# The S5 recurrence as real scans on VectorE, with its small transfers spread over SyncE's queue

## The chip, the cores and the metric

The kernel runs on one core of one Trainium2 chip. The metric is the device time of one execution in microseconds (us); less is better.

## The reference, cut to what matters

The reference is one layer of a recurrent decoder for 1024 prompt tokens and 8 x 8 sample tokens of width 1024. What the change touches is the S5 branch, a diagonal complex recurrence over time; what fills most of the time is the PEER mixer, which fetches 128 expert rows of `u` and `v` for every token.

```python
def s5_branch(u, h0_re, h0_im, ...):                 # u: (n, l, 512)
    abr, abi = mag * jnp.cos(li * dt), mag * jnp.sin(li * dt)
    bur, bui = einsum(u, B_re), einsum(u, B_im)      # per group of 16 channels, 64 states
    _, _, hr, hi = lax.associative_scan(_cplx_combine, (ar, ai, bur, bui), axis=1)
    y = einsum(hr, C_re) - einsum(hi, C_im) + d_skip * u
    y = gelu(y); return y * sigmoid(y @ w_glu + b_glu), hr[:, -1], hi[:, -1]

def peer_block(tb):                                  # 128 tokens, 8 heads, 16 experts a head
    idx, g = top_k of product keys
    act = gelu(einsum('thkd,td->thk', u_tab[idx], tb))
    return einsum('thk,thkd->td', g * act, v_tab[idx])
```

## The kernel before

The tokens form nine tiles, which go through in three chunks: tiles 0 to 2 (384 tokens), 3 to 5 (384) and 6, 7 and the sample rows (320). For each chunk there is a *front*: norm, the projections `xa`, `xb` and `gb`, the S5 branch, eight heads of a second recurrence (RG-LRU), gates, `wout`, and PEER's queries and top-k. Chunk 0's front runs alone, as a prologue of about 468 us. Then comes the loop of 1088 *picks*. A pick is one gather of 1 MB by GpSimd (`ring<-in_uv,idxu`, line 1493) into a ring of eight slots; VectorE forms a dot product with it (line 1420), ScalarE a coefficient and a diagonal matrix (lines 912 to 923), and TensorE's products `psC` (line 680) use it up and free the slot. The fronts of chunks 1 and 2 are woven into the picks of the chunk before: TensorE takes their pieces by a credit for each pick and notes in `mark[c, name, j]` the pick at which a piece was placed; the other engines take their steps at a mark plus a fixed number of picks. Every engine works strictly in the order written.

The S5 branch takes eight tokens as a block. Its path: `xaT` goes to DRAM (`su`, line 1528); eight loads of 16 x 32 pieces bring it back regrouped into `uT` (line 1533); TensorE's products `m1` (line 445) form each block's input state, four batches b in two `psF` buffers, and VectorE copies them into `V` (lines 1177 and 1178). GpSimd then runs the complex recurrence from block to block, three operations a block (lines 1462 to 1464), for 48, 48 and 32 blocks; in the loop one block stands between two gathers. TensorE's products `m3` and `cx` (lines 467 and 477) give the outputs, ScalarE the gelu `yg`, eight stores take `yg` to DRAM (`sy`, line 1545), one load brings it back as `yaT` (line 1548) for the `glu` projection.

SyncE issues all plain transfers in order. The weights of the front go into a ring of five blocks (`wr`, line 1516) in the order of `stream(c)`; a load waits until TensorE is through with the block five places ahead (`used`). The S5 transfers stand in the same queue between the weights, so what comes behind them waits with them. `v_ok` counts batches of `V` (TensorE's third and fourth batch wait for it), `chain_ok` the finished recurrence, `yg_ok` batches of outputs.

## Time and profile before

| what | value |
|---|---|
| median of 3 runs | 3741.78 us (3737.51 to 3742.5) |
| the profiled execution | 3733.82 us, its span 3732.0 us |
| prologue, 0 to 468 us | TensorE busy 409.09, VectorE 189.90, 127 GB/s |
| loop, 468 to 3732 us | TensorE 2407.22, VectorE 2313.06, ScalarE 1280.35, GpSimd 1402.18 of 3264, 388 GB/s |
| GpSimd, gathers | 1088, 1275.9 us busy, 1344.9 us idle for a free slot |
| VectorE, dots | 1088, 1317.9 us busy |

Busy time is the time in which an engine executed; a gather's transfer itself shows as moved GB/s. The granted clock (PEclk) is a share of full speed. "A <-B" behind an idle time names what ended it.

### The profile page before, as it was taken

To read this page: it belongs to the slowest core of one execution; us is meant where nothing else is said; L and a number is where in the kernel's file an instruction comes from. 1 tells how busy PE (TensorE), PEld (TensorE's weight loads), DVE (VectorE), ACT (ScalarE), POOL (GpSimd) and SP (SyncE) were. 2 spreads that over 40 slices of the span, in tenths; PEclk is the share of its full clock that TensorE was granted. 3 is DMA by queue.
4 is the path that set the end of the run, shared out by engine and by line. 5 is a ranking of instruction groups with operands and counts; after the bars stand their busy time and mean duration, and the time that the engine had idled before them with its cause. 6 is when DMAs were issued, how large, how long until landed. Compare 5 with 4: busy or idle time off the path is not lost.

```text
span 3732.0 us, 36951 instructions
## 1 busy us (share of the span) xinstructions
PE 2816.3 (75%) x9988; PEld 1225.3 (33%) x9988; DVE 2503.0 (67%) x6218; ACT 1381.3 (37%) x3790; POOL 1455.4 (39%) x1493
## 2 busy tenths in 40 slices
PE   7899776876779988957678688878756666666575
PEld 5565432332334423413334344224311122122121
DVE  7710388668646668977687566579867666667784
ACT  2410123335344433233354444242223444434443
POOL 0500033447534333344275343343444344444442
PEclk9989988988789989988788799889868888898887
DMA  5543299998989999999999999999999999999995
GB/s 171 138 126 119 85 393 394 403 351 319 349 349 418 419 417 415 358 414 419 372 353 370 353 419 419 412 404 420 383 420 420 379 387 388 380 421 421 410 414 218
DMA packets 246572, 1326.57 MB, mean 355 GB/s; under 512 B 53136, under 2 KB 65936, under 8 KB 106320
## 3 DMA queue, kind: packets, MB, share of 16 engines
q0 software_dynamic: 156672, 1140.92, 75.4%
q1 hardware_dynamic: 89696, 183.30, 14.0%
q8 instruction: 83, 1.36, 0.1%
q14 instruction: 121, 0.99, 0.1%
HBM read 1305.87 MB, written 18.25 MB: 355 GB/s over the span
## 4 chain that ended last, share of the span: by engine, by line
DMA 34%; DVE 17%; issue 17%; PE 16%; ACT 5%; SPq 4%; POOL 2%; DVEq 0%; POOLq 0%; ACTq 0%
DMA ring<-in_uv,idxu 31%; PE psC L680 7%; DVE ring L1420 7%; PE psF L365 5%; SPq L1533 2%; SPq L1545 2%; PE psF L561 2%; POOL ring L1493 2%; DVE sih L1257 1%; PE psF L641 1%; DVE srep L1253 1%; DVE sih L1262 1%; ACT dg L923 1%; DMA su<-xaT 1%; ACT coef L916 1%
## 5 line engine op out<-in xcount | busy, mean ns | idle before, releaser
L1493 POOL DMA_INDIRECT ring<-in_uv,idxu x1088 | 1275.9, 1173 | 2079.2 <-PE psC L680 1344.9
L680 PE MATMUL psC<-ring,dg 128*64 128x512 f32 x4352 | 1275.7, 712 | 733.8 <-ACT dg L923 731.1
L1420 DVE CUSTOM_DVE_ANT_0 ring<-ring,xn2c 128x1024 f32<-128x1024 f32 x1088 | 1317.9, 1227 | 704.6 <-DMA ring<-in_uv,idxu 693.8
L680 PEld LDWEIGHTS psC<-ring,dg 128*64 128x64 f32 x4352 | 335.5, 154 | 1505.7 <-issue 1503.2
L912 ACT ACTIVATE act<-dot 128x2 f32<-128x2 f32 x544 | 110.6, 203 | 1586.8 <-DVE dot L1420 1585.2
L365 PE MATMUL psF<-xnT,wr 128*128 128x384 f32 (+1 forms) x1728 | 569.2, 481 | 8.8 <-DVE V L1178 7.1
L365 PEld LDWEIGHTS psF<-xnT,wr 128*128 128x128 f32 x1728 | 324.7, 193 | 283.1 <-issue 100.0
L923 ACT ACTIVATE dg<-fold,coef 128x64 f32<-128x64 f32 x1088 | 320.6, 340 | 30.6 <-PE psC L680 29.6
L916 ACT ACTIVATE coef<-act,gw 128x1 f32<-128x1 f32 x1088 | 261.1, 287 | 17.9
L365 PE MATMUL psF<-xn2T,wr 128*128 128x384 f32 (+1 forms) x768 | 256.4, 479 | 1.2 <-ACT xn2T L832 1.2
L912 ACT ACT_TABLE_LOAD x152 | 195.0, 1283 | 41.4 <-DVE dot L1420 38.9
L365 PEld LDWEIGHTS psF<-xn2T,wr 128*128 128x128 f32 x768 | 140.4, 192 | 114.5 <-issue 44.8
L641 PE MATMUL psF<-wgate,xn3T 128*128 128x512 f32 (+1 forms) x288 | 146.7, 639 | 0.0
L561 PE MATMUL psF<-wr,mgT 128*128 128x512 f32 (+1 forms) x288 | 135.2, 617 | 1.9 <-DVE mgT L1209 1.9
L365 PE MATMUL psF<-yaT,wr 128*128 128x384 f32 (+1 forms) x288 | 101.8, 501 | 36.1 <-DMA yaT<-sy 36.1
L365 PE MATMUL psF<-ybT,wr 128*128 128x384 f32 (+1 forms) x384 | 126.8, 476 | 0.0
L1204 DVE TENSOR_TENSOR sgb<-psF,sgb 128x384 f32<-128x384 f32 (+1 forms) x24 | 12.8, 533 | 119.9 <-PE psF L365 119.7
L890 ACT ACT_TABLE_LOAD x72 | 92.4, 1283 | 1.3
L365 PEld LDWEIGHTS psF<-ybT,wr 128*128 128x128 f32 x384 | 70.6, 190 | 60.7 <-issue 22.7
L1420 DVE DVE_READ_ACCUMULATOR2_ANT dot<- 128x1 f32 x1088 | 89.1, 82 | 0.0
L641 PEld LDWEIGHTS psF<-wgate,xn3T 128*128 128x128 f32 (+1 forms) x288 | 51.2, 196 | 106.4 <-issue 106.4
L365 PEld LDWEIGHTS psF<-yaT,wr 128*128 128x128 f32 x288 | 57.2, 203 | 83.8 <-DMA yaT<-sy 39.7
(250 smaller groups left out, 2428.8 us busy)
## 6 DMA issues: line engine op xcount, KB each, us to landing
wr<-in_w_wq SPq DMA_DIRECT2D x48, 512.0 KB, 7.9
ring<-in_uv,idxu POOLq DMA_INDIRECT x1088, 12.6
wr<-in_w_xb SPq DMA_DIRECT2D x24, 512.0 KB, 7.8
wr<-in_w_gb SPq DMA_DIRECT2D x24, 512.0 KB, 5.7
wr<-w_m SPq DMA_DIRECT2D x24, 512.0 KB, 5.2
wr<-in_w_ga SPq DMA_DIRECT2D x24, 512.0 KB, 7.9
...
```

Of the source, the lines that this page charges most:

```text
L365: ins = nc.tensor.matmul(psF[:, bank, 0:n], w[:, k, :], moving[:, k, 0:n], start=(k == 0), stop=(k == kn - 1))
L561: ins = nc.tensor.matmul(psF[0:rows, 3 * half + i, :], mgT[:, 2 * kk + f, P * i:P * i + rows], w[:, f, :], start=(kk + f == 0), stop=(kk + ...
L641: ins = nc.tensor.matmul(psF[0:rows, 4 + half, :], xn3T[:, f, 0:rows], wgate[:, f, 512 * half:512 * (half + 1)], start=(f == 0), stop=(f = ...
L680: ins = nc.tensor.matmul(psC[TS * half:TS * (half + 1), ab, :], dg[:, G % DIAGS, :], ring[:, G % RING, D + 512 * half:D + 512 * (half + 1) ...
L890: nc.scalar.activation(expt[0:n], top[0:n], ACT.Exp, bias=gate_sum[0:n, 0:1], accum_out=gate_sum[0:n, 1:2])
L912: nc.scalar.activation(act[:, s, 2 * q:2 * q + 2], dot[:, G % TOPK:G % TOPK + 2], ACT.Gelu_apprx_tanh).then_inc(g.act_ok, 1)
L916: nc.scalar.activation(coef[:, s, 2 * q + k:2 * q + k + 1], act[:, s, 2 * q + k:2 * q + k + 1], ACT.Copy, scale=gw[:, s, 2 * q + k:2 * q + ...
L923: nc.scalar.activation(dg[:, (G + k) % DIAGS, :], fold[:], ACT.Copy, scale=coef[:, s, 2 * q + k:2 * q + k + 1]).then_inc(g.diag_ok, 1)
L1420: ins = v.tensor_tensor_reduce(ring[:, G % RING, 0:D], ring[:, G % RING, 0:D], xn2c[:, side_of(G, o), :], 1.0, 0.0, ALU.mult, ALU.add, dot ...
L1493: pool.indirect_dma_start(out=ring[:, G % RING, :], out_offset=None, in_=a["uv"], in_offset=bass.IndirectOffsetOnAxis(ap=idxu[:, u % 2, k: ...
L1533: sp.dma_start(uT[GC * j:GC * (j + 1), :, 0:k.nbt], a["su"].rearrange("(g c) x -> c g x", c=GC)[:, :, j * k.nbt:(j + 1) * k.nbt]).then_inc ...
L1545: sp.dma_start(a["sy"].rearrange("(g c) x -> c g x", c=GC)[:, :, j * k.nbt:(j + 1) * k.nbt], yg[GC * j:GC * (j + 1), :, 0:k.nbt]).then_inc ...
```

## The change

GpSimd's recurrence goes. On VectorE, `rotation()` builds a table once, in the prologue between `skip_taps()` and `recurrence(1)`: the rotations of the states' phase over 48 blocks (in `tmpb`), and their shrinkage in a block, `rho`. The table is written to DRAM (`rot`) and read back as `turn` by chunks 1 and 2. `states()` multiplies each batch of `psF` by the table, which turns the complex recurrence into one of real numbers with the factor `rho`; 32 scans (16 pairs of groups, real and imaginary) run it, and two products and two sums turn it back. The `m1` pieces of chunks 1 and 2 come behind head 3 rather than head 1, and `m3` 14 picks behind `m1` rather than nb + 8. SyncE issues the loads of `uT` in these chunks two at a time between weight blocks, and stores each of the four batches of `yg` by itself, in eight transfers of a quarter's size.

```diff
@@ -85,12 +85,17 @@
     return (G - first_slot(o)) % picks_of(o) // HALF
+def state_head(c):
+    return 2 if c == 0 else 3
 def stream(c):
     early = [("xa", f) for f in range(4)]
     for h in range(KD):
         early += [("xb", h), ("gb", h)]
-        if h == (2 if c == 0 else 1):
+        if h == state_head(c):
             early += [("m1", b) for b in range(4)]
     early += [(n, b) for b in range(4) for n in ("m3", "cx")]
     late = [("ga", 0), ("gp", 0)] + [("glu", m) for m in range(4)] + [("yb", 0), ("ya", 0)]
@@ -433,7 +440,7 @@
             k = PARTS[c]
             yield from till(mark[c, "xa", 3] + 14)
             pe.wait_ge(g.ut_in, 16 * STEP * (c + 1))
-            pe.wait_ge(g.gate_ok, 2 * (KD * c + (2 if c == 0 else 1)))
+            pe.wait_ge(g.gate_ok, 2 * (KD * c + state_head(c)))
             for b in range(4):
                 w = weights(c, "m1", b).rearrange("p (q n) -> p q n", n=P)
                 if b >= 2:
@@ -453,7 +460,7 @@
         def s5_steps(c):
             k = PARTS[c]
-            yield from till(mark[c, "m1", 3] + k.nb + 8)
+            yield from till(mark[c, "m1", 3] + 14)
             pe.wait_ge(g.chain_ok, c + 1)
             pe.wait_ge(g.xb_ok, KD * (c + 1))
             for b in range(4):
@@ -1088,6 +1095,56 @@
             v.tensor_tensor(Ksb[:, :, 0:GC], Ksb[:, :, 0:GC], dk[:], ALU.add).then_inc(g.kd_ok, 1)
+        def rotation():
+            tab = tmpb[:, 0:BLKS * 2 * PAIRS].rearrange("p (b r g) -> p b r g", b=BLKS, r=2)
+            tmp = M1T[:].rearrange("p g r j c -> p (g r j c)")
+            big, small = tmp[:, 0:BLKS * PAIRS].rearrange("p (b g) -> p b g", b=BLKS), tmp[:, BLKS * PAIRS:2 * BLKS * PAIRS]
+            small = small.rearrange("p (b g) -> p b g", b=BLKS)
+            def unit(lo, hi):
+                re, im = tab[:, lo:hi, 0], tab[:, lo:hi, 1]
+                f, e = big[:, 0:hi - lo], small[:, 0:hi - lo]
+                tt(f, re, re, ALU.mult)
+                tt(e, im, im, ALU.mult)
+                tt(f, f, e, ALU.add)
+                own(v.tensor_scalar(f, f, -0.5, 1.5, ALU.mult, ALU.add))
+                tt(re, re, f, ALU.mult)
+                tt(im, im, f, ALU.mult)
+            def times(to, n, at):
+                wr_, wi_ = (tab[:, at:at + 1, i].broadcast_to([P, n, PAIRS]) for i in range(2))
+                f, e = big[:, 0:n], small[:, 0:n]
+                tt(f, tab[:, 0:n, 0], wr_, ALU.mult)
+                tt(e, tab[:, 0:n, 1], wi_, ALU.mult)
+                tt(f, f, e, ALU.subtract)
+                tt(e, tab[:, 0:n, 0], wi_, ALU.mult)
+                tt(tab[:, to:to + n, 1], tab[:, 0:n, 1], wr_, ALU.mult)
+                tt(tab[:, to:to + n, 1], tab[:, to:to + n, 1], e, ALU.add)
+                own(v.tensor_copy(tab[:, to:to + n, 0], f))
+            ve.wait_ge(g.m1_tr, 8)
+            own(v.tensor_copy(tab[:, 0, 0], cs))
+            own(v.tensor_copy(tab[:, 0, 1], sn))
+            unit(0, 1)
+            for _ in range(3):
+                times(1, 1, 0)
+                own(v.tensor_copy(tab[:, 0], tab[:, 1]))
+                unit(0, 1)
+            n = 1
+            while n < BLKS:
+                m = min(n, BLKS - n)
+                times(n, m, n - 1)
+                n += m
+            unit(0, BLKS)
+            own(v.tensor_scalar(t1, mag, 1.0, None, ALU.mult))
+            for _ in range(3):
+                tt(t1, t1, t1, ALU.mult)
+            v.tensor_copy(rho[:], t1).then_inc(g.rot_ok, 1)
+            ve.wait_ge(g.rot_ok, 1)
         def front(c, start):
             k = PARTS[c]
             n = k.n
@@ -1170,13 +1227,72 @@
                 v.tensor_tensor(ybT[:, h, 0:n], ggs[h % 2][:, 0:n], dn[:, 0:n], ALU.mult).then_inc(g.yb_ok, 1)
             def states():
+                tab = tmpb[:, 0:BLKS * 2 * PAIRS].rearrange("p (b r g) -> p b r g", b=BLKS, r=2) if c == 0 else turn
+                if c > 0:
+                    own(v.tensor_copy(V[:, 0], carry[:]))
+                else:
+                    own(v.memset(V[:, 0], 0.0))
+                steps = [(1, k.nb + 1, 0)] if not k.sample else [(1, k.nb, 0), (k.nbt, k.nbt + 1, k.nb - 1)]
                 for b in range(4):
                     yield mark[c, "m1", b] + 3
                     ve.wait_ge(g.used, AT[c, "m1", b] + 1)
+                    if b == 0 and c > 0:
+                        ve.wait_ge(g.rot_in, 16 * c)
                     src = psF[:, 4 + b % 2, 0:8 * k.nbt].rearrange("p (q r n) -> p n r q", q=4, r=2)
-                    own(v.tensor_copy(V[:, 1:k.nb, :, 4 * b:4 * b + 4], src[:, 0:k.nb - 1]))
-                    v.tensor_copy(V[:, k.nbt:k.nbt + 1 + k.nbt - k.nb, :, 4 * b:4 * b + 4],
-                                  src[:, k.nb - 1:k.nbt]).then_inc(g.v_ok, 1)
+                    ps = slice(4 * b, 4 * b + 4)
+                    for lo, hi, at in steps:
+                        w = hi - lo
+                        v.tensor_tensor(V[:, lo:hi, :, ps], src[:, at:at + w],
+                                        tab[:, at:at + w, 0:1, ps].broadcast_to([P, w, 2, 4]), ALU.mult)
+                        ins = v.tensor_tensor(prod[:, at:at + w, :, ps], src[:, at:at + w],
+                                              tab[:, at:at + w, 1:2, ps].broadcast_to([P, w, 2, 4]), ALU.mult)
+                    if k.sample:
+                        ins = v.tensor_copy(V[:, k.nbt + 1:k.nbt + 1 + SB, :, ps], src[:, k.nb:k.nbt])
+                    ins.then_inc(g.v_ok, 1)
+                yield mark[c, "m1", 3] + 5
+                ve.wait_ge(g.v_ok, 4 * (c + 1))
+                for lo, hi, at in steps:
+                    w = hi - lo
+                    v.tensor_tensor(V[:, lo:hi, 0], V[:, lo:hi, 0], prod[:, at:at + w, 1], ALU.add)
+                    ins = v.tensor_tensor(V[:, lo:hi, 1], V[:, lo:hi, 1], prod[:, at:at + w, 0], ALU.subtract)
+                own(ins)
+                own(v.tensor_tensor(cp_u[:], V[:, 0], rho[:].unsqueeze(1).broadcast_to([P, 2, PAIRS]), ALU.mult))
+                own(v.tensor_tensor(V[:, 1], V[:, 1], cp_u[:], ALU.add))
+                w = steps[0][1] - 1
+                for half in range(2):
+                    yield mark[c, "m1", 3] + 6 + half
+                    for p in range(PAIRS):
+                        ins = v.tensor_tensor_scan(V[:, 1:1 + w, half, p], rho[:, p:p + 1].broadcast_to([P, w]),
+                                                   V[:, 1:1 + w, half, p], 0.0, ALU.mult, ALU.add)
+                own(ins)
+                if k.sample:
+                    own(v.tensor_tensor(cp_u[:], V[:, k.nb - 1], rho[:].unsqueeze(1).broadcast_to([P, 2, PAIRS]), ALU.mult))
+                    own(v.tensor_tensor(V[:, k.nbt], V[:, k.nbt], cp_u[:], ALU.add))
+                yield mark[c, "m1", 3] + 8
+                for lo, hi, at in steps:
+                    w = hi - lo
+                    ins = v.tensor_tensor(prod[:, at:at + w], V[:, lo:hi], tab[:, at:at + w, 1:2].broadcast_to([P, w, 2, PAIRS]), ALU.mult)
+                own(ins)
+                yield mark[c, "m1", 3] + 9
+                for lo, hi, at in steps:
+                    w = hi - lo
+                    ins = v.tensor_tensor(V[:, lo:hi], V[:, lo:hi], tab[:, at:at + w, 0:1].broadcast_to([P, w, 2, PAIRS]), ALU.mult)
+                own(ins)
+                for lo, hi, at in steps:
+                    w = hi - lo
+                    v.tensor_tensor(V[:, lo:hi, 0], V[:, lo:hi, 0], prod[:, at:at + w, 1], ALU.subtract)
+                    ins = v.tensor_tensor(V[:, lo:hi, 1], V[:, lo:hi, 1], prod[:, at:at + w, 0], ALU.add)
+                own(ins)
+                if k.sample:
...
+                v.tensor_copy(carry[:], V[:, k.nbt]).then_inc(g.chain_ok, 1)
+                ve.wait_ge(g.chain_ok, c + 1)
             if c == 0:
                 softplus()
             yield from conv(0)
@@ -1187,8 +1303,9 @@
                     yield from conv(h + 1)
                 if c == 0 and h == 1:
                     skip_taps()
+                    rotation()
                 yield from recurrence(h)
-                if h == (1 if c == 0 else 0):
+                if h == state_head(c) - 1:
                     yield from states()
             yield mark[c, "glu", 3] + 4
@@ -1445,48 +1562,15 @@
         pool.wait_ge(g.ident_ok, 1)
         nc.gpsimd.tensor_tensor(fold[:], ident[:, 0:TS], ident[:, TS:P], ALU.add).then_inc(g.fold_ok, 1)
-        def front(c):
...
-        for _ in front(0):
-            pass
         pool.wait_ge(g.cx_out, 128)
+        pool.wait_ge(g.rot_out, 16)
         for p in PARTS:
-            side = Side(front(p.c + 1) if p.c + 1 < NCH else iter(()))
...
                 for h in range(HEADS):
...
-                    if u == p.end * HEADS - 1:
-                        side.rest()
...
-                        side.upto(G)
                         if G >= RING:
                             pool.wait_ge(g.slot_free, G - RING + 1)
                         alone(pool)
@@ -1528,24 +1612,33 @@
             sp.dma_start(a["su"].rearrange("(f p) x -> p f x", p=P)[:, :, 0:k.n], xaT[:, :, 0:k.n]).then_inc(g.su_out, 16)
...
+            if c > 0:
+                yield
             sp.wait_ge(g.su_out, 16 * (c + 1))
+            if c > 0:
+                sp.wait_ge(g.rot_out, 16)
+                sp.dma_start(turn[:, 0:k.nb].rearrange("p b r g -> p (b r g)"),
+                             a["rot"][:, 0:k.nb * 2 * PAIRS]).then_inc(g.rot_in, 16)
             for j in range(STEP):
                 sp.dma_start(uT[GC * j:GC * (j + 1), :, 0:k.nbt],
                              a["su"].rearrange("(g c) x -> c g x", c=GC)[:, :, j * k.nbt:(j + 1) * k.nbt]).then_inc(g.ut_in, 16)
-        def s5_output(c):
+                if c > 0 and j % 2:
+                    yield
+        def s5_output(c, b):
             k = PARTS[c]
-            if k.sample:
+            if k.sample and b == 0:
...
-            sp.wait_ge(g.yg_ok, 4 * (c + 1))
+            sp.wait_ge(g.yg_ok, 4 * c + b + 1)
             for j in range(STEP):
-                sp.dma_start(a["sy"].rearrange("(g c) x -> c g x", c=GC)[:, :, j * k.nbt:(j + 1) * k.nbt],
-                             yg[GC * j:GC * (j + 1), :, 0:k.nbt]).then_inc(g.sy_out, 16)
-            sp.wait_ge(g.sy_out, 16 * STEP * (c + 1))
-            sp.dma_start(yaT[:, :, 0:k.n], a["sy"].rearrange("(f p) x -> p f x", p=P)[:, :, 0:k.n]).then_inc(g.ya_in, 16)
+                sp.dma_start(a["sy"][P * b:P * (b + 1)].rearrange("(g c) x -> c g x", c=GC)[:, :, j * k.nbt:(j + 1) * k.nbt],
+                             yg[GC * j:GC * (j + 1), 8 * b:8 * b + 8, 0:k.nbt]).then_inc(g.sy_out, 16)
+            if b == 3:
+                sp.wait_ge(g.sy_out, 16 * STEP * 4 * (c + 1))
+                sp.dma_start(yaT[:, :, 0:k.n], a["sy"].rearrange("(f p) x -> p f x", p=P)[:, :, 0:k.n]).then_inc(g.ya_in, 16)
         def s5_matrices():
@@ -1589,7 +1682,9 @@
...
                 if AT[c, name, j] == AT[c, "xa", 3] + WRING:
-                    s5_input(c)
+                    shuffle = s5_input(c)
+                if AT[c, "xa", 3] + WRING <= AT[c, name, j] <= AT[c, "m1", 0]:
+                    next(shuffle, None)
                 if c == 0 and (name, j) == ("xb", 1):
...
@@ -1599,8 +1694,12 @@
                     s5_matrices()
                 if c == 0 and (name, j) == ("m3", 0):
                     s5_outputs()
-                if AT[c, name, j] == AT[c, "cx", 3] + WRING:
-                    s5_output(c)
+                if c == 0 and (name, j) == ("m3", 1):
+                    sp.wait_ge(g.rot_ok, 1)
+                    sp.dma_start(a["rot"], tmpb[:, 0:BLKS * 2 * PAIRS]).then_inc(g.rot_out, 16)
+                for b in range(4):
+                    if AT[c, name, j] == AT[c, "cx", b] + WRING:
+                        s5_output(c, b)
```

On VectorE in the prologue, before: from `skip_taps()` (`dk`, `Ksb`) over `recurrence(1)` to the first copies into `V`.

```order
L1085 TENSOR_TENSOR dk<-dbc,ident 16x512
L1088 TENSOR_TENSOR Ksb<-Ksb,dk 16x32x16
L1148 TENSOR_SCALAR dn<-rt 128x384
L1149 RECIPROCAL dn<-dn 128x384
L1150 SCALAR_TENSOR_TENSOR av<-rt,dn 128x384
L1151 TENSOR_TENSOR ig<-ig,xcB 128x384
L1152 TENSOR_TENSOR ig<-ig,dn 128x384
L1156 TENSOR_TENSOR ig<-ig,rt 128x384
L1165 SCALAR_TENSOR_TENSOR dn<-av,ig 128x384
L1166 COPY nlru<-dn 128x1
L1170 TENSOR_TENSOR ybT<-ggB,dn 128x384
L1177 COPY V<-psF 128x94x4
L1178 COPY V<-psF 128x2x4
```

The same place after: the last rows of the rotation table (of its 103 instructions), and the start of `recurrence(1)`.

```order
L964 TENSOR_TENSOR tmpb<-tmpb,M1T 128x16x16
L1125 COPY tmpb<-M1T 128x16x16
L964 TENSOR_TENSOR M1T<-tmpb 128x768 x2
L964 TENSOR_TENSOR M1T<-M1T 128x768
L1111 TENSOR_SCALAR M1T<-M1T 128x768
L964 TENSOR_TENSOR tmpb<-tmpb,M1T 128x48x16 x2
L1141 TENSOR_SCALAR s5s<-s5s 128x16
L964 TENSOR_TENSOR s5s<-s5s 128x16 x3
L1144 COPY rho<-s5s 128x16
L1205 TENSOR_SCALAR dn<-rt 128x384
```

All of the table stands between `Ksb` and `recurrence(1)`, whose first row is `dn<-rt`. Behind the four batches of `V`, after, also on VectorE in the prologue; `prod` is the second product of a batch, and the last row begins `conv(3)`:

```order
L1247 TENSOR_TENSOR prod<-psF,tmpb 128x96x4
L1256 TENSOR_TENSOR V<-V,prod 128x48x16
L1257 TENSOR_TENSOR V<-V,prod 128x48x16
L1259 TENSOR_TENSOR cp_u<-V,rho 128x32
L1260 TENSOR_TENSOR V<-V,cp_u 128x32
L1265 SCALAR_TENSOR_TENSOR V<-rho,V 128x48 x32
L1274 TENSOR_TENSOR prod<-V,tmpb 128x1536
L1279 TENSOR_TENSOR V<-V,tmpb 128x1536
L1283 TENSOR_TENSOR V<-V,prod 128x48x16
L1284 TENSOR_TENSOR V<-V,prod 128x48x16
L1294 COPY carry<-V 128x32
L1179 COPY xpad<-nconv 128x3
```

These rows stand between the last batch and `conv(3)`, where nothing stood before. On SyncE in chunk 1, before, the way in:

```order
L1516 DMA wr<-in_w_xb 128x1024
L1516 DMA wr<-in_w_gb 128x1024
L1528 DMA su<-xaT 128x4x384
L1533 DMA uT<-su 16x32x48 x8
L1516 DMA wr<-w_m 128x1024 x4
L1522 DMA wri<-in_w_ri 128x256
L1516 DMA wr<-in_w_xb 128x1024
```

After:

```order
L1612 DMA su<-xaT 128x4x384
L1600 DMA wr<-in_w_xb 128x1024
L1620 DMA turn<-rot 128x1536
L1623 DMA uT<-su 16x32x48 x2
L1600 DMA wr<-in_w_gb 128x1024
L1606 DMA wri<-in_w_ri 128x256
L1623 DMA uT<-su 16x32x48 x2
L1600 DMA wr<-in_w_xb 128x1024
L1623 DMA uT<-su 16x32x48 x2
L1600 DMA wr<-in_w_gb 128x1024
L1623 DMA uT<-su 16x32x48 x2
L1600 DMA wr<-w_m 128x1024 x4
```

The loads of `uT` are now parted by weight blocks of heads 2 and 3. On SyncE in chunk 1, before, the way out:

```order
L1516 DMA wr<-w_m 128x1024
L1516 DMA wr<-w_cx 128x1024
L1516 DMA wr<-in_w_ga 128x1024
L1516 DMA wr<-in_w_gp 128x1024
L1516 DMA wr<-in_w_glu 128x512 x2
L1545 DMA sy<-yg 16x32x48 x8
L1548 DMA yaT<-sy 128x4x384
L1516 DMA wr<-in_w_glu 128x512 x2
```

After:

```order
L1600 DMA wr<-w_cx 128x1024
L1637 DMA sy<-yg 16x8x48 x8
L1600 DMA wr<-w_m 128x1024
L1600 DMA wr<-w_cx 128x1024
L1637 DMA sy<-yg 16x8x48 x8
L1600 DMA wr<-in_w_ga 128x1024
L1600 DMA wr<-in_w_gp 128x1024
L1637 DMA sy<-yg 16x8x48 x8
L1600 DMA wr<-in_w_glu 128x512 x2
L1637 DMA sy<-yg 16x8x48 x8
L1641 DMA yaT<-sy 128x4x384
L1600 DMA wr<-in_w_glu 128x512 x2
```

The stores now start behind the third `cx` block and stand ahead of `m3` 3, `ga`, and two pairs of `glu`.

## Rows read from the trace of the kernel before

**Rows 1.** Busy time by stretch, us, loop only; the first line names the columns.

```profile
core 0: us, PE busy (x) PEld busy (x) DVE busy (x) ACT busy (x) POOL busy (x), PEclk, DMA share, GB/s
698.00:791.00 93.00, 67.05 (x335) 31.86 (x334) 58.99 (x128) 31.01 (x89) 29.99 (x27) 0.85 0.98 364
791.00:917.00 126.00, 107.96 (x351) 46.80 (x349) 107.99 (x202) 66.38 (x146) 90.06 (x132) 0.93 0.91 336
917.00:967.00 50.00, 20.85 (x57) 5.45 (x56) 36.59 (x76) 22.70 (x54) 35.92 (x55) 0.66 0.83 290
967.00:1036.00 69.00, 56.99 (x314) 33.11 (x316) 41.47 (x85) 29.19 (x82) 31.54 (x32) 0.85 1.00 398
1036.00:1086.00 50.00, 29.89 (x92) 12.69 (x88) 19.82 (x42) 19.23 (x42) 10.67 (x10) 0.73 0.77 288
1086.00:1290.00 204.00, 196.15 (x662) 88.29 (x664) 124.57 (x267) 93.74 (x233) 82.99 (x71) 1.00 1.02 419
1761.00:1826.00 65.00, 40.78 (x146) 18.76 (x142) 48.67 (x115) 21.33 (x69) 20.15 (x18) 0.83 0.98 368
1826.00:2009.00 183.00, 136.46 (x600) 66.92 (x600) 143.43 (x332) 84.94 (x202) 111.05 (x158) 0.86 0.95 358
2009.00:2078.00 69.00, 55.48 (x284) 28.04 (x284) 53.99 (x119) 36.78 (x98) 28.54 (x23) 0.80 1.01 410
2078.00:2127.00 49.00, 27.79 (x98) 13.60 (x100) 23.56 (x47) 19.97 (x43) 12.41 (x12) 0.77 0.80 292
```

**Rows 2.** SyncE in order of time: start, duration, line, transfer, count (chunk 1).

```profile
721.37 38.07 SPq L1533 DMA_DIRECT2D uT<-su  x8
...
1005.67 41.15 SPq L1545 DMA_DIRECT2D sy<-yg  x8
```

**Rows 3.** TensorE in order of time, [idle before <-releaser] in brackets (chunk 1).

```profile
763.89 3.66 PE L445 MATMUL psF<-uT,wr 128*64 128x48 f32 x64 [20.20 <-DMA wr<-w_m]
...
1057.03 9.58 PE L365 MATMUL psF<-yaT,wr 128*128 128x384 f32 x20 [19.53 <-DMA yaT<-sy]
```

**Rows 4.** Groups by line, GpSimd, 917 to 967 us: busy, mean ns, idle before.

```profile
L1493 POOL DMA_INDIRECT ring<-in_uv,idxu x14 | 16.8, 1201 | 11.7 <-POOL V L1464 10.8 <-PE psC L680 0.8
```

**Rows 5.** VectorE in order of time: operations by size, from prologue and chunk 2.

```profile
32.76 0.59 DVE L957 TENSOR_TENSOR s5s<-s5s 128x16 f32<-128x16 f32 x3
...
36.28 0.42 DVE L957 TENSOR_TENSOR bb<-bb,tmpb 128x256 f32<-128x256 f32 x1
...
49.75 2.29 DVE L1065 TENSOR_TENSOR M1T<-M1T,tmpb 128x2048 f32<-128x2048 f32 x1
...
110.86 0.96 DVE L1165 TENSOR_TENSOR_SCAN dn<-av,ig 128x384 f32<-128x384 f32 x1
...
1896.60 0.82 DVE L1165 TENSOR_TENSOR_SCAN dn<-av,ig 128x320 f32<-128x320 f32 x1
```

**Rows 6.** VectorE in order of time, prologue, around the four copies into `V`.

```profile
105.63 0.36 DVE L1148 TENSOR_SCALAR dn<-rt 128x384 f32<-128x384 f32 x1 [2.11 <-ACT rt L760]
...
112.51 0.54 DVE L1177 COPY V<-psF 128x376 f32<-128x376 f32 x1
...
117.69 0.17 DVE L1178 COPY V<-psF 128x8 f32<-128x8 f32 x1
...
123.97 0.48 DVE L1126 TENSOR_SCALAR xcB<-xpad,par 128x384 f32<-128x384 f32 x1 [6.04 <-ACT xpad L736]
```

**Rows 7.** TensorE in order of time, prologue, products of the S5 branch.

```profile
104.95 2.08 PE L445 MATMUL psF<-uT,wr 128*64 128x48 f32 x64 [1.88 <-issue]
113.40 3.66 PE L445 MATMUL psF<-uT,wr 128*64 128x48 f32 x64 [6.38 <-DVE V L1178]
...
180.49 3.65 PE L467 MATMUL psF<-uT,wr 128*128 128x48 f32 x16 [4.26 <-POOL carry L1474]
```

**Rows 8.** Chain that ended last, 470 to 1300 us: start, duration, what.

```profile
1015.74 9.10 SPq L1545
```

**Rows 9.** Page, DMA issues: transfer, queue, count, median us to landing.

```profile
ring<-in_uv,idxu POOLq DMA_INDIRECT x1088, 12.6
```

44 lines of the change are left out of this document (14 added, 30 removed).

## The prediction

> **What bounds the kernel now.** I read the busy table of stretches first, because shares of the whole run mix a prologue with a loop. After 468 us the program is bound by its gathers: where nothing disturbs them, they and the weights move 419 GB/s (the row from 1086) [rows 1]. At that rate a stretch of T us that moved G GB/s has lost T x (1 - G/419). The first front woven into the loop (chunk 1) loses 12.2 us in 698 to 791, 25.0 in 791 to 917, 15.4 in 917 to 967, 3.5 in 967 to 1036 and 15.6 in 1036 to 1086, 71.7 in all; chunk 2 loses 7.9, 26.6, 1.5 and 14.9, 50.9 in all [rows 1]. **So the loop can give back 122.6 us at most**, and the change touches parts of it only. Then I looked for what ends last in each of these stretches. Between 698 and 791 TensorE stands 20.20 us for the weight block of `m1`, which SyncE queued behind eight small loads of `uT` whose issues took 38.07 us [rows 2, 3]. Between 917 and 967 the gathers' own engine is late: 10.8 of the 11.7 us that GpSimd idled before its 14 gathers were spent on the recurrence's `V` (line 1464) [rows 4]. Between 1036 and 1086 TensorE stands 19.53 us for `yaT`, behind eight small stores of 41.15 us [rows 2, 3]. Between 791 and 917 VectorE is busy 107.99 of 126 us, and in 1826 to 2009 143.43 of 183: there VectorE is itself near the bound [rows 1].
>
> The prologue (0 to 468 us) is another matter. No gathers flow, TensorE works through chunk 0's front in order, and the first gather waits for all of it. What delays TensorE there delays the end one to one.
>
> **The change part by part.**
>
> *Prologue, the rotation table.* `rotation()` stands on VectorE ahead of `recurrence(1)`, which stands ahead of `states()`. I count 103 instructions: 69 of at most 32 elements, 7 of 64, 7 of 128, 14 of 256 and 6 of 768. Three adds of 16 elements follow each other at 0.59/3 = 0.20 us, with the gap 0.21; 256 elements take 0.42, with the gap 0.46; 2048 take 2.29 [rows 5]. On the line through the last two, (2.29 - 0.42)/1792 = 1.04 ns an element, 64, 128 and 768 come to 0.25, 0.32 and about 1.0 with the gap. Sum: 69 x 0.21 + 7 x 0.25 + 7 x 0.32 + 14 x 0.46 + 6 x 1.0 = 14.5 + 1.8 + 2.2 + 6.4 + 6.0 = **30.9 us**. VectorE idles 2.11 us in that place today, waiting for `rt` [rows 6], so `recurrence(1)` starts 28.8 later. Each of the four batches of `V` then costs two operations of 384 elements instead of copies of 0.54 and 0.17 [rows 6], about 0.4 more, and the last two now follow on TensorE rather than on the copies: some 1.1. TensorE has only two `psF` buffers for `m1`; its third and fourth product already wait for `V` today, 6.38 us [rows 7], so the whole delay reaches it: products and head 3's projections start about 29.9 us later.
>
> Two things go the other way or come on top. The products `m3` wait 4.26 us for the chain on GpSimd today [rows 7]; the VectorE chain is done long before, so that goes. But the work behind the last batch now stands on VectorE too (next paragraph, 16.5 us), ahead of `conv(3)`, which today starts after a pause of 6 us; conv and gates of heads 3 and 4 come up to 10 us late, of which I put 2 on TensorE. **29.9 - 4.3 + 2 = about +27 us.** Below it: 64 products of line 445 take 2.08 us in one place and 3.66 in another; the eight groups of `m3` and `cx`, 3.65 us the first [rows 7], would lose 8 x 3.65 x (1 - 2.08/3.66) = 12.6 if the pause left TensorE at the quicker of these: 29.9 - 4.3 - 12.6 = 13. Above it: the 10 us of late convs all on TensorE, 36.
>
> *Loop, work that moves to VectorE.* Scans of 384 and 320 elements take 0.96 and 0.82 us [rows 5]: 2.2 ns an element, 0.12 fixed, so one of 48 is about 0.23 and with its gap 0.255. Chunk 1 gets two adds of 768 (1.9 with gaps), 0.4 for the carry, 32 scans (8.2), two products of 1536 (1.8 each), two more adds (1.9) and a copy (0.2): 16.2 us, say 16.5; with the growth of the four batches 18. Chunk 2, with 31 elements and the sample rows, comes to 16 and 18.
>
> By the Trainium skill ("VectorE: DVE Perf Modes", "The TRN2 errata — SBUF-src ops pay a fixed extra latency per instruction") small operations pay a fixed cost each and should be tiled at 512 elements or more, which speaks against 32 scans of 48; by its formula for adds, (N+151)/0.96, each would be 0.21 us and the 32 scans 6.6 instead of 8.2. Our adds of 16 elements agree with the rule; no run here shows a scan of 48.
>
> *GpSimd's recurrence goes.* It leaves 917 to 967 free of its wait. The bound is the stretch's whole loss, 15.4; its recorded idle time of 10.8 less what other waits take its place gives 6. I take **-13**, since 10.8 is nearer to the top and GpSimd's tensor operations go as well. In 791 to 917 the same removal helps, but 18 us of VectorE work are pushed into 126 us that hold 108 already: 126 against 126. If dots come due in bunches it loses up to 14 of those 18; if the new work fits the idle 18 us, it wins up to 10 of the 25 lost: I take **+2**. In 1826 to 2009 there are 40 us idle on VectorE and 32 blocks leave GpSimd: between -15 and +8, I take **-3**.
>
> *Input loads in pairs.* The packets are the same in number. While gathers flow a small transfer is slow: one store of 512 pieces holds the queue 9.10 us [rows 8], so a pair costs up to 18 us ahead of each of four weight blocks. TensorE takes a block each 8 to 9 us (some 45 blocks in 388 us) and the ring of five blocks gives a lead of about 34. Today's single stall of 20.20 lets the gathers in flight run out (12.6 us from issue to landing [rows 9]), which is why it costs about 12 us a time rather than 20. Four pairs at 9 to 18 us each can eat the lead by 4 x (18 - 8.6) = 38, leaving a short stall or two; or at 9 us nothing at all. From -14 to +14 over both chunks, **+2** taken, since the measured store is nearer to 18 a pair.
>
> *Output in batches.* 32 transfers of 128 pieces replace 8 of 512; the last batch is a quarter, so `yaT` can start earlier. But SyncE now waits for each batch's `yg` ahead of weights: the loads of `m3` 3, `ga` 0 and the first `glu` queue behind batches 0 to 2, and their consumers stand ahead of `yaT`'s. Lost today in the two places: 15.6 + 14.9 = 30.5. All of it gone is -28, the same stall moved ahead and doubled at one place +12; I take **-6**.
>
> *Table reads.* `turn` is 786 and 524 KB, 3.1 us at 419 GB/s, **+3**. Writing it (786 KB in the prologue, on SyncE ahead of weights that are in no hurry) I cost at nothing, since DMA is half idle there; uncovered it is 2. VectorE waits for `turn` before the first `V` of a chunk, with the picks' dots queued behind it; SyncE issues that read before the eight loads that `m1` itself waits for, so it has landed by then.
>
> **Sum:** +27 - 13 + 2 - 3 + 2 - 6 + 3 = **+12 us**. Against the profiled execution (span 3732.0, run 3733.82) that is 3746; the median of the runs shown lies 8 us above that execution, so 3741.78 + 12 = **3754**.
>
> **The rivals.**
>
> *Faster: the queue stalls really vanish.* If pairs and batches fit into the lead, the 20 us stalls go in both chunks (-12 and -8 of loss) and so does most of 30.5 (-25); with GpSimd's -13 and the prologue's +27 and +3 that is about -18 with VectorE's burst hidden beside gathers: **3724**. For it: TensorE is what frees slots, and both stalls are its longest. Against: the pieces on the queue are as many. Decides from: `yaT` wait under 8 us in both chunks and no new wait over 10.
>
> *Same: the prologue costs half.* If the small products come at the quicker pace, +13 to +15, and the loop gives its 15: **3742**. For it: TensorE's own clock, by the two durations above; against: both stand in the same prologue, and most of the groups have the slower one.
>
> *Slower still.* VectorE's 18 us in a stretch with 18 idle puts dots late, the slots free late and the ring drains: the loss of 14 named above in chunk 1 instead of +2, and of 8 in chunk 2 instead of -3: 12 + 12 + 11 = +35, **3777**. It decides from VectorE over 0.95 busy in 791 to 917.
>
> *GpSimd held up by VectorE's two-input operations.* GpSimd needs 82.99/71 = 1.17 us a gather and one gather is due each 2.87 us [rows 1], so it has 1.7 to spare. If it could not work during VectorE's new 16.5 us, the 12.6 us in flight less a restart of 4 would cover half: +8 a chunk, with the forecast's +12 **3770**. Against it: VectorE is busy 61% of the undisturbed stretch, with two-input dots, and GpSimd still keeps 419 GB/s there.
>
> The Trainium skill ("SBUF — State Buffer", "🔬 SBUF: two separate sides") has this as a rule: VectorE and GpSimd share a port pair as an exclusive lock, and a GpSimd-issued DMA then "cannot write the descriptors". The undisturbed stretch speaks against a price worth the name.
>
> *The change not doing what it says* (loads not in pairs, scans late) is excluded by the order of instructions.
>
> **How the numbers follow.** Forecast (+8 to +25) 0.42; slower still 0.07; held up 0.04; same 0.22; faster 0.25. The range leaves out the worst of slower still and the best of faster: 3727 (a little above the faster rival) to 3782 (the prologue's upper bound of 36 and 3 for the table, with the rest of the loop even: +39, and the whole of slower still under it). A measurement of this kernel tells 0.2%, 7.5 us, from no change. Faster by more than that 0.25, within 0.22, slower 0.53.
>
> **What would show it.** The prologue: first gather at about 495 instead of 468, with TensorE waiting some 35 us for `V` between the second and third `m1` product. The recurrence: no GpSimd wait on `V`, and over 380 GB/s where 290 stood. VectorE: scans of 0.23 to 0.26 us, dots late behind them. The queue: TensorE's wait for `m1` weights split, `yaT`'s wait shorter. It is wrong if the first gather comes before 481, if scans take twice as long, or if the two fronts together lose under 85 us or over 130.

## The result, and the profile of the changed kernel

The changed kernel takes 3704.98 us (median of 4 runs, 3698.64 to 3707.67) against 3741.16 before; the ratio is 0.9902, 95% interval 0.9889 to 0.9914. That is 36 us faster, where 12 us slower was forecast, and it lies outside the range given. The profiled execution took 3707.67 us, with a span of 3705.8; that is the slowest of its four, and the profile of before came from an execution (3733.82) that lay under all the timed ones, so the two profiles differ by 26 us only.

The busy time of the loop in stretches, changed kernel, in the columns of [rows 1]; the stretches up to 989 us and from 1827 us end within a pick of those of before, that at 1064 three picks short; 1110 to 1290 is an undisturbed stretch behind chunk 1's S5 branch:

```profile
725.00:813.00 88.00, 72.88 (x233) 31.74 (x232) 63.75 (x131) 36.37 (x94) 30.83 (x24) 0.92 1.03 377
813.00:944.00 131.00, 97.42 (x426) 43.25 (x424) 113.67 (x239) 62.97 (x140) 39.87 (x34) 0.87 0.84 331
944.00:989.00 45.00, 39.08 (x254) 24.00 (x252) 35.47 (x76) 22.65 (x59) 16.16 (x14) 0.85 1.01 392
989.00:1064.00 75.00, 56.30 (x188) 23.61 (x184) 40.67 (x83) 34.30 (x78) 22.07 (x22) 0.84 0.88 346
1110.00:1290.00 180.00, 165.71 (x556) 72.84 (x552) 111.22 (x240) 81.65 (x203) 72.67 (x62) 0.98 1.01 425
1827.00:2000.00 173.00, 121.26 (x553) 58.11 (x552) 151.52 (x404) 82.94 (x197) 57.39 (x50) 0.84 0.94 364
2000.00:2083.00 83.00, 64.38 (x300) 34.89 (x301) 54.78 (x120) 37.43 (x99) 26.86 (x24) 0.73 0.97 371
```

Two things stand in it. The first was looked for: the stretch that moved 290 GB/s before, between 917 and 967 us [rows 1], has become 944 to 989 and moves 392. The second was not: from 1110 to 1290 us, where none of the changed instructions runs, the kernel moves 425 GB/s. Before it was 419 [rows 1]. The loop's disturbed stretches explain only a part of the gain; the undisturbed ones are faster too.

TensorE in order of time in the prologue, changed kernel, to be laid beside [rows 7]:

```profile
114.22 2.08 PE L452 MATMUL psF<-uT,wr 128*64 128x48 f32 x64 [1.88 <-issue]
149.63 3.67 PE L452 MATMUL psF<-uT,wr 128*64 128x48 f32 x64 [33.33 <-DVE prod L1247]
154.41 10.59 PE L372 MATMUL psF<-xnT,wr 128*128 128x384 f32 x32 [1.11 <-DVE prod L1247]
...
212.56 1.88 PE L474 MATMUL psF<-uT,wr 128*128 128x48 f32 x16
214.37 2.05 PE L484 MATMUL psF<-V,wr 64*128 64x48 f32 x32
216.35 2.05 PE L474 MATMUL psF<-uT,wr 128*128 128x48 f32 x16
218.33 3.69 PE L484 MATMUL psF<-V,wr 64*128 64x48 f32 x32
224.13 3.65 PE L474 MATMUL psF<-uT,wr 128*128 128x48 f32 x16 [2.11 <-ACT yg L779]
```

The wait for `V` between the second and the third `m1` product, 6.38 us before, is 33.33 us, and the wait of 4.26 us for GpSimd's carry ahead of `m3` is gone. The first three groups of `m3` and `cx` are also quicker than the 3.65 us of [rows 7], the later ones are not. VectorE at the same place (first and last instruction of the table, the first two operations of a batch, the scans, the second product):

```profile
111.17 0.15 DVE L1128 COPY tmpb<-s5s 128x16 f32<-128x16 f32 x1
...
141.22 0.17 DVE L1144 COPY rho<-s5s 128x16 f32<-128x16 f32 x1
...
148.47 0.56 DVE L1245 TENSOR_TENSOR V<-psF,tmpb 128x384 f32<-128x384 f32 x1
148.94 0.55 DVE L1247 TENSOR_TENSOR prod<-psF,tmpb 128x384 f32<-128x384 f32 x1
...
156.70 5.07 DVE L1265 TENSOR_TENSOR_SCAN V<-rho,V 128x48 f32<-128x48 f32 x32
...
163.60 1.76 DVE L1279 TENSOR_TENSOR V<-V,tmpb 128x1536 f32<-128x1536 f32 x1
```

The table takes 141.39 - 111.17 = 30.2 us.

### The profile page after: what moved, and what is told of

It reads as the page before. It is cut to its first block, busy times and chain, and to the rows that moved or that the text cites. A ratio compares the mean times of both kernels' runs of the same rounds, so it can differ in the third digit from the quotient of the medians.

```text
span 3705.8 us, 36893 instructions
## 1 busy us (share of the span) xinstructions
PE 2815.8 (76%) x9988; PEld 1221.4 (33%) x9988; DVE 2561.9 (69%) x6473; ACT 1382.0 (37%) x3790; POOL 1272.6 (34%) x1097
## 4 chain that ended last, share of the span: by engine, by line
DMA 33%; PE 27%; DVE 25%; issue 9%; ACT 4%; SPq 1%; POOL 1%; DVEq 0%; POOLq 0%; ACTq 0%
DMA ring<-in_uv,idxu 29%; PE psF L372 12%; DVE ring L1537 9%; PE psC L687 8%; PE psF L568 3%; PE psF L648 1%; DVE sih L1374 1%; DVE srep L1370 1%; DMA wr<-in_w_xb 1%; DMA o_y<-xn 1%; DVE sih L1379 1%; POOL ring L1577 1%; DMA wr<-w_m 1%; DVE sv L1366 1%; ACT coef L923 1%
## 5 line engine op out<-in xcount | busy, mean ns | idle before, releaser
L568 PEld LDWEIGHTS psF<-wr,mgT 128*128 128x128 f32 (+1 forms) x288 | 51.1, 186 | 84.1 <-issue 81.5
```

The source lines that it names most:

```text
L568: ins = nc.tensor.matmul(psF[0:rows, 3 * half + i, :], mgT[:, 2 * kk + f, P * i:P * i + rows], w[:, f, :], start=(kk + f == 0), stop=(kk + ...
```

## The experiments

All times are medians; a ratio is against runs of before that were taken on the same chip.

**First question: is the higher rate of the undisturbed stretches part of the change, or of the execution?** Four runs: two in which no instruction is changed, and two that each hold one part of the change.

The kernel before once more, no edit:

> The kernel before, unchanged, profiled again beside the others. In the two profiles at hand the undisturbed stretches of the loop move 417 to 420 GB/s before and 424 to 427 after, though nothing of the change stands in them; that alone is some 23 us of the difference. If the rate belongs to the execution or the chip, this profile shows about 425 in 1110 to 1290 us and a span near 3710. If it belongs to the change, it shows 419 again and a span of 3732 to 3741.

Measured: 3741.45 us, ratio 1.000 (0.999 to 1.0011), 419 GB/s in 1110 to 1290 us. The rate does not belong to the chip or the execution.

The kernel before with the new DRAM scratch declared:

```diff
-    "x3": (P * (NT - KEEP), D),
+    "x3": (P * (NT - KEEP), D), "rot": (P, 2 * PAIRS * BLKS),
```

> The kernel before with the DRAM scratch that the change adds (128 x 1536 words) declared and never used; every instruction is as before. If the higher rate in the undisturbed stretches comes from where the tensors then lie in memory, this shows 425 GB/s there and some 20 to 25 us less than before. If not, 419 GB/s and the time of before, within 0.2%.

Measured: 3740.06 us, ratio 1.0001 (0.9991 to 1.001), 419 GB/s. The place of tensors in DRAM is not it.

The scans without the queue edits:

```diff
-                if AT[c, "xa", 3] + WRING <= AT[c, name, j] <= AT[c, "m1", 0]:
-                    next(shuffle, None)
+                if c > 0 and AT[c, name, j] == AT[c, "m1", 0]:
+                    for _ in shuffle: pass
...
-                for b in range(4):
-                    if AT[c, name, j] == AT[c, "cx", b] + WRING:
-                        s5_output(c, b)
+                if AT[c, name, j] == AT[c, "cx", 3] + WRING:
+                    s5_output(c)
```

> The changed kernel with both edits to the queue undone: the loads of uT stand eight in a row before m1, the stores of yg eight in a row behind gp as before; rotation, scans, and the later place of m1 stay. The forecast's terms without its queue terms: +27 - 13 + 2 - 3 + 3 = +16 us against before. If the queue edits carry nothing, it is as fast as the changed kernel, -36. If GpSimd's removal and a steadier gather stream carry the gain and the queue edits a part, between: -10 to -25, with two stalls of about 20 us at m1 and yaT in each chunk.

Measured: 3706.93 us, ratio 0.9911 (0.9895 to 0.9928): all but 2 to 4 of the changed kernel's 36 us, and 425 GB/s where nothing is changed. Beside the scans the queue edits carry next to nothing.

The queue edits without the scans: `states()`, GpSimd's `front` and the wait of `s5_steps` as before, the table neither built nor read, the later `m1` and all else as in the changed kernel.

> The changed kernel's queue edits and its later m1 alone: GpSimd's recurrence as before, no rotation, no scans, copies into V as before. The prologue then begins its gathers at 468 us as before. By the forecast's queue terms (+2 - 6): -4 us against before. If the queue edits carry the loop's gain: -30 to -50, since the prologue's +28 is not paid. If the loop's gain comes from GpSimd's removal: within 8 us of before.

Measured: 3723.07 us, ratio 0.9948 (0.9931 to 0.9965), 16 to 19 us faster, which fits none of the three expectations, and again 425 GB/s in 1110 to 1290 us. Scans alone and queue alone share no work in that stretch. What they share is the list of small tiles: both have the new `rho` of 64 B, and one lacks `cp_t` of 256 B. Every tile behind moves by that. By the addresses in the compiled programs, the gather ring begins 78,016 B into each partition before (304 x 256 + 192), 77,824 B (304 x 256) in the changed kernel and with scans alone, and 78,080 B (305 x 256) with the queue alone.

**Second question: is it the ring's address?** The same unused tile goes into the kernel before and into the changed one:

```diff
     carry = put("carry", [P, 2, PAIRS])
+    gap = put("gap", [P, PAIRS])
```

> The kernel before with one unused tile of 64 B behind carry, nothing else: every tile behind it lies 64 B higher, so that the gather ring begins at a multiple of 256 B in each partition (before: 64 B below one; in the changed kernel the new and the dropped small tiles happen to bring it to a multiple as well). If the ring's place makes the rate of the undisturbed stretches: 425 GB/s in 1110 to 1290 us where before shows 419, and 16 to 24 us less than before. If the rate comes with the change's code, 419 GB/s and no difference.

Measured: 3713.43 us, ratio 0.9928 (0.9908 to 0.9949). Busy time of one stretch, before with the tile:

```profile
1110.00:1290.00 180.00, 175.85 (x597) 78.28 (x593) 113.63 (x246) 84.17 (x211) 71.19 (x63) 1.00 1.01 425
```

One unused tile of 64 B gives 27 to 29 us, three quarters of what the change gave, and the rate is 425 GB/s.

> The changed kernel with the same unused tile of 64 B: its ring then begins 64 B above a multiple of 256 B. If the ring's place makes the rate: 419 GB/s in the undisturbed stretches and 16 to 24 us more than the changed kernel, so some 12 to 20 us under before, which is what the change's own work is worth. If the rate comes with the code: as fast as the changed kernel.

Measured: 3732.61 us, ratio 0.998 (0.9964 to 0.9995). Busy time of the same stretch, changed kernel with the tile:

```profile
1110.00:1290.00 180.00, 166.00 (x552) 73.01 (x550) 108.50 (x236) 80.89 (x202) 70.84 (x61) 0.98 1.02 418
```

With the ring off its multiple of 256 B, the rate falls back and the change is worth 0.2%, 7 to 10 us. That is its own work. With the ring on the multiple in both kernels the difference is the same, 3713.43 - 3704.98 = 8 us. And the queue edits without the scans, which lay 16 to 19 us under before, are 7 to 10 us slower than before with the tile (3723.07 against 3713.43): what they seemed to gain was the ring's.

The tile moves everything behind it, so the next run moves the ring by 64 B, leaves what stands ahead of it, and moves what stands behind it by 128 B:

```diff
+    gap = put("gap", [P, PAIRS])
     RINGS = put.at[0]
     ring = put("ring", [P, RING, 2 * D])
+    gap2 = put("gap2", [P, PAIRS])
     FRONT = put.at[0]
```

> The kernel before with 64 B of gap directly ahead of the gather ring and 64 B directly behind it: the ring begins at a multiple of 256 B, while the small tiles, dots' operands and everything ahead stay where they were and the weight ring moves from 64 B below such a multiple to 64 B above one. If the gathers' own destination makes the rate: 425 GB/s in the undisturbed stretches and all of the 28 us of the earlier shift. If the weights' or the small tiles' place matters too: less than half of it.

Measured: 3713.31 us, ratio 0.993 (0.9913 to 0.9946), 425 GB/s: the whole of it, with the weight ring and the small tiles still off a multiple of 256 B:

```profile
1110.00:1290.00 180.00, 176.51 (x597) 79.23 (x596) 114.14 (x247) 85.11 (x210) 74.91 (x64) 1.00 1.01 425
```

And with 192 B of tile in place of 64:

```diff
+    gap = put("gap", [P, 3 * PAIRS])
```

> The kernel before with 192 B of unused tile behind carry: the ring begins 128 B above a multiple of 256 B. If multiples of 128 B are enough: 425 GB/s and some 28 us less than before. If it takes 256 B: 419 GB/s and no difference to before.

Measured: 3742.01 us, ratio 1.0002 (0.999 to 1.0014); a multiple of 128 B does nothing:

```profile
1110.00:1290.00 180.00, 172.61 (x583) 77.25 (x583) 112.31 (x244) 83.38 (x206) 73.31 (x61) 1.00 1.02 419
```

The Trainium skill ("DMA: Bandwidth & Descriptors", "How a descriptor splits into AXI transactions") says that transactions of 256 B start at addresses that are multiples of 256 B, and that a descriptor that starts elsewhere costs more of them. The runs agree in the 256 and in that 128 does not do. The page speaks of reads; here it is the written end, in SBUF, that was off. By its count a row of 8 KB would touch 33 pieces in place of 32, 3% more, an estimate from the page; the runs show 425 / 419, 1.4%, and not the transactions themselves.

**Third question: what is GpSimd's recurrence worth, ring apart?** The kernel before with the 64 B tile, and its recurrence left out in the loop:

```diff
-            for b in range(k.nb):
+            for b in range(k.nb if c == 0 else 0):
```

> The kernel before with the 64 B tile, and GpSimd's recurrence over blocks left out in chunks 1 and 2 (the copy of carry stays), so that part of the S5 branch is not computed. It shows what the 80 x 3 operations between gathers cost beside everything else, against the run with the tile alone. By the forecast's terms (-13, and what stands in -2 and +3 before VectorE's share): -20 to -25. If GpSimd's recurrence also held the gathers back in the stretches that I gave to VectorE: -35 to -50.

Measured: 3676.26 us, ratio 0.9824 (0.9799 to 0.9848): 37 us under the kernel with the tile alone (3713.43). GpSimd's groups by line at the same place of the program, first before with the tile, 920 to 972 us:

```profile
L1494 POOL DMA_INDIRECT ring<-in_uv,idxu x15 | 17.7, 1177 | 12.5 <-POOL V L1465 10.0 <-PE psC L681 2.5
L1463 POOL TENSOR_TENSOR cp_t<-A,V 128x64 f32<-128x64 f32 x14 | 8.5, 611 | 0.3
L1465 POOL TENSOR_TENSOR V<-V,cp_u 128x32 f32<-128x32 f32 x14 | 8.2, 586 | 1.1
L1464 POOL TENSOR_TENSOR cp_u<-cp_t 128x32 f32<-128x32 f32 x14 | 5.5, 394 | 1.1
```

and without the recurrence, 905 to 960 us:

```profile
L1494 POOL DMA_INDIRECT ring<-in_uv,idxu x20 | 24.6, 1232 | 33.0 <-PE psC L681 28.6 <-issue 4.4
```

15 gathers in 52 us, held by `V`, became 20 in 55 us, held by free slots. Counted by the ends of the same picks' dots in the two traces, the gain is 8.0 us in picks 103 to 137, 13.4 in 137 to 151, 5.1 in 151 to 163, and 14.0 in 437 to 485 (chunk 2); the rest changes by under 3. One such stretch is known to some 5 us only: before with the ring alone moved, which does the same work as before with the tile, has the same median, and against its trace the four gains are 10.0, 9.0, 5.7 and 7.3.

**Fourth question: does the table in the prologue reach the first gather?** It stands ahead of `recurrence(0)`, where VectorE idles:

```diff
+                if c == 0 and h == 0:
+                    rotation()
                 if c == 0 and h == 1:
                     skip_taps()
-                    rotation()
```

> The changed kernel with rotation() moved ahead of recurrence(0) in the prologue, where VectorE idles 19.91 us for rt. If the table's 31 us reach the first gather one to one, as the forecast says, this gives back the idle time: -17 to -20 us against the changed kernel, first gather near 478. If the first gather waits for something else, no difference.

Measured: 3693.46 us, ratio 0.9861 (0.9834 to 0.9887), 12 to 15 us less than the changed kernel. TensorE in order of time:

```profile
122.29 3.66 PE L452 MATMUL psF<-uT,wr 128*64 128x48 f32 x64 [9.24 <-issue]
131.18 3.66 PE L452 MATMUL psF<-uT,wr 128*64 128x48 f32 x64 [5.23 <-DVE prod L1247]
135.96 12.84 PE L372 MATMUL psF<-xnT,wr 128*128 128x384 f32 x32 [1.11 <-DVE prod L1247]
```

The wait of 33.33 us is 5.23, and head 3's projections start at 135.96 rather than 154.41. The first gather's dot ends at 487.8 us rather than 504.1: 16 us, a little under what was expected, since the first `m1` products now come 8 us later.

**Fifth question: the rest of the change.** First the scans alone, with `m1` of chunks 1 and 2 behind head 1:

```diff
-    return 2 if c == 0 else 3
+    return 2 if c == 0 else 1
```

> The kernel of scans alone (loads in a row, stores in a row) with m1 of chunks 1 and 2 back behind head 1, where before has it. If the later place of m1 carries part of the gain (more of the weight ring's lead, VectorE's steps elsewhere): 6 to 15 us slower than the scans alone. If it only moves the stall at uT along: within 5 us of them.

Measured: 3715.09 us, ratio 0.9926 (0.9909 to 0.9942), 8 us over the scans alone (6 by the ratios). Pick by pick chunk 1's front comes out 2 us quicker than with the scans alone, though the stall stands at other picks. Chunk 2's front, picks 383 to 539, takes 7.5 us longer, with a wait for `m1`'s weights of 22.6 us rather than 17.0. The two profiles part by another 8 us in the last 60 picks, where nothing differs. So the 8 us between the medians may be chunk 2's front; a single stretch can differ by as much between two executions, so this stays open.

Then the early table with the queue edits undone, that is, with the two edits shown at the scans alone and at the early table:

> The changed kernel with the table ahead of recurrence(0) and both queue edits undone (loads of uT eight in a row, stores of yg eight in a row). If the queue edits are worth nothing beside the scans: within 4 us of the run with the early table, 3693. If pairs and batches shorten the two stalls: 8 to 20 us slower.

Measured: 3687.08 us, ratio 0.9856 (0.984 to 0.9873). It is the fastest version that computes everything, 18 us under the changed kernel. It is 6 us under the one with the queue edits, but only 2 by the ratios, which these runs can't tell from nothing. What the edits do shows in TensorE's waits. In order of time, changed kernel, chunk 1:

```profile
782.66 2.90 PE L372 MATMUL psF<-xnT,wr 128*128 128x384 f32 x4 [7.54 <-DMA wr<-in_w_gb]
811.20 2.90 PE L372 MATMUL psF<-xnT,wr 128*128 128x384 f32 x4 [6.95 <-DMA wr<-in_w_gb]
844.80 1.10 PE L452 MATMUL psF<-uT,wr 128*64 128x48 f32 x16 [13.31 <-DVE prod L1247]
1036.01 9.05 PE L372 MATMUL psF<-yaT,wr 128*128 128x384 f32 x20 [14.88 <-DMA yaT<-sy]
```

and chunk 2:

```profile
1844.53 2.47 PE L372 MATMUL psF<-xnT,wr 128*128 128x320 f32 x4 [14.24 <-DMA wr<-in_w_xb]
2039.17 3.61 PE L474 MATMUL psF<-uT,wr 128*128 128x40 f32 x16 [14.14 <-DMA wr<-w_m]
```

Beside them the scans alone, with both edits undone:

```profile
823.74 0.67 PE L452 MATMUL psF<-uT,wr 128*64 128x48 f32 x8 [11.25 <-DMA wr<-w_m]
842.94 1.10 PE L452 MATMUL psF<-uT,wr 128*64 128x48 f32 x16 [11.32 <-DVE prod L1247]
1036.29 8.65 PE L372 MATMUL psF<-yaT,wr 128*128 128x384 f32 x20 [18.45 <-DMA yaT<-sy]
```

The pairs turn one wait of 11.25 us for `m1`'s weights into 7.54 and 6.95 for `gb`'s, which stand behind the pairs. The batches shorten the wait for `yaT` by 4 us in chunk 1, and in chunk 2 no wait for `yaT` is left (16.6 us with the scans alone), but a block of `m3` waits 14.14 us behind them. Both kernels also have a wait that the change made: `m1`'s third batch waits 11 to 13 us for `prod`, since VectorE, busy with dots and the other recurrence, comes late to the new products (before: 5.75 us).

## Why the prediction was wrong

**The account.** From before to the changed kernel, in medians: the ring's place -28 (3742 to 3713, before with the tile); leaving GpSimd's recurrence out of the loop -37 (3676); rotation, scans, table reads and the later `m1` +31 (3707, scans alone); queue edits -2 (3705), within what these runs can tell. Of the +31, 21 are the prologue: the first dot ends at 504.3 us with the scans alone and at 483.4 before with the tile. In the loop the scans alone keep 16.3 of the 24.6 us that the missing recurrence gained between picks 77 and 383, and 14.0 of 15.2 between 383 and 539. Against the forecast's sum, ring apart: prologue +21 for +27; GpSimd's recurrence, VectorE's work and the table reads -30 for -11; queue -2 for -4. That is -11 where +12 was forecast, near the 7 to 10 us that the two kernels differ by with their rings alike.

**The step that failed first is one that the prediction did not have.** It took the undisturbed rate as fixed at 419 GB/s and made it the ceiling of the loop's gain. The change to the list of tiles, one line taken out and one put in, stands in the diff but was read as without effect. It moved the ring onto a multiple of 256 B and raised that ceiling to 425. Over the whole loop of 3200 us that would be 45 us; 28 came, since not every stretch runs at the ceiling (from 3200 to 3650 us before moves 408 GB/s and the changed kernel 407). Without it the changed kernel is at 3732.61, ratio 0.998: inside the range given, though on the other side of zero.

**The second step that failed: GpSimd's recurrence was mis-sized, not misplaced.** In the stretch read from [rows 4] I took -13; measured 13.4 against one trace and 9.0 against another, so that the first agrees so closely is luck. But the neighbours held as much again, 8.0 and 5.1 us, and chunk 2 held 14.0 (7.3 against the other trace). For these I had put GpSimd's gain and VectorE's new load into one term, +2 and -3, because VectorE was 0.86 and 0.78 busy. Chunk 1's terms together were -11, chunk 2's -3; measured with the scans alone they are -16 and -14. So VectorE's 18 us (with table reads and the later `m1`) cost about 8 in chunk 1 and about 1 in chunk 2, from one execution each: most of the burst found room. My "slower still" priced it at 14 and 8. VectorE was 113.67 of 131 us busy in that stretch, not over 0.95.

**The prologue was right in place and mechanism, and a little too dear.** The table was forecast at 30.9 us and took 30.2; the wait of 4.26 us at `m3` went; the wait of 35 us for `V` was 33.33; the first gather came at 496.60 us, for about 495. The forecast +27 compares with +28.9 between the two profiles, but with +20.9 against a typical execution of before (with the tile). The reason for the difference between the two is 128 products of TensorE with `CX` at 77 us. In the profile that I argued from:

```profile
77.19 14.07 PE L425 MATMUL psF<-CX,bb 64*16 64x128 f32 x128 [4.60 <-DVE s5s L1080]
```

The same program's second profile, the first experiment:

```profile
77.25 21.37 PE L425 MATMUL psF<-CX,bb 64*16 64x128 f32 x128 [4.57 <-DVE s5s L1080]
```

Busy time from 77 to 98 us, columns of [rows 1], the profile that I argued from and then the second:

```profile
77.00:98.00 21.00, 20.81 (x149) 15.17 (x150) 8.05 (x14) 7.50 (x12) 0.00 (x0) 0.85 0.03 4
77.00:98.00 21.00, 20.75 (x127) 14.67 (x128) 2.75 (x7) 4.11 (x7) 0.00 (x0) 0.50 0.00 1
```

The granted clock was 0.85 of full speed in the one and 0.50, TensorE's lower level (1.2 of 2.4 GHz), in the other. From 60 to 77 us, ahead of these products, TensorE was busy 12.59 and 12.68 us at a granted 0.90 in both; why the clock differs is not shown. In the second profile the next products are slower too, 13.19 us rather than 10.59, and the first dot ends at 485.3 us rather than 475.1. Of the changed kernel and the twelve experiments, eleven profiles have 21.37, one 21.33 and one 17.71. So the execution that I argued from was a lucky one, 10 us short in the prologue, and setting its time 8 us under the median was no more than that.

That leaves 6 us between +27 and +21. Beside the second profile of before the terms can be read one by one:

```profile
115.59 0.36 DVE L1148 TENSOR_SCALAR dn<-rt 128x384 f32<-128x384 f32 x1 [4.43 <-ACT rt L760]
...
127.87 10.59 PE L365 MATMUL psF<-xnT,wr 128*128 128x384 f32 x32 [0.84 <-DVE V L1178]
```

VectorE idles 4.43 us there in place of 2.11, so more of the table is absorbed, and head 3's projections start 154.41 - 127.87 = 26.5 us later, where I took 29.9. And the quicker small products that my lower bound of 13 asked for came in part: three of the eight groups of `m3` and `cx` took 1.88 to 2.05 us in place of 3.65 to 3.69, 5 us in all, of the 12.6 that all eight would have given; new waits of 2.11 and 0.82 us took 3 of that back. From 212 to 219 us the granted clock was 0.94, and TensorE had run without a pause since 154.41; from 219 to 239 us, where the other five groups run, it was 0.50. Before, with the pause of 4.26 us ahead, it was 0.50 for all eight.

**The scans were dearer in the forecast than on the chip.** I took 0.23 us each from scans of 384 and 320 elements, and 0.255 with a gap. All scans of the changed kernel by line (duration in ns, least, median and most):

```profile
L1265 DVE TENSOR_TENSOR_SCAN V<-rho,V x96: 202/236/278, 156.7 to 1911.8; 128x48 f32<-128x48 f32 x64, 128x31 f32<-128x31 f32 x32
```

The median over both sizes is 0.236, and one of 48 elements takes 0.25 in the prologue, near the forecast; but 32 took 5.07, 0.158 each: no wait stands between them, and each starts before the last has ended. The Trainium skill's formula for adds ("VectorE: DVE Perf Modes", "The TRN2 errata — SBUF-src ops pay a fixed extra latency per instruction") would give 0.21 each for scans of 48, an estimate from the page. At 0.158 the trace is below that as well, so the rule did not count against the scans here.

**The queue edits came out small, as forecast**, for the reason given: the pieces are as many, and weights that stand behind them wait instead. Only their sum was measured: -4 was forecast, -2 came beside the scans and +2 to +6 beside the early table. The rival by which the stalls vanish is refuted; the kernel became faster without them vanishing. `yaT`'s wait in chunk 1 is 14.88 us, not under 8, and new waits of 14.24 and 14.14 us stand in chunk 2. That rival was also added up wrong: its terms, -12, -8, -25, -13, +27 and +3, make -28, which is 3714, and not the -18 and 3724 by which the range's lower end of 3727 was set.

**GpSimd held up by VectorE's operations** is not seen. VectorE's new work of chunk 1 runs from 844 to 882 us. GpSimd's idle time before the gathers of the stretch around it, 813 to 944 us, and of 944 to 989 us, where `V` held it before, belongs to free slots:

```profile
L1577 POOL DMA_INDIRECT ring<-in_uv,idxu x34 | 39.9, 1173 | 95.5 <-PE psC L687 85.1 <-issue 10.4
L1577 POOL DMA_INDIRECT ring<-in_uv,idxu x14 | 16.2, 1154 | 31.7 <-PE psC L687 27.5 <-issue 4.2
```

A gather takes GpSimd 1.17 and 1.15 us there, and 1.17 in the undisturbed stretch of before [rows 1].
